# The order of three pieces of TensorE work in the expert stage of a two-layer decoder trunk

## The chip, the cores and the metric

The kernel runs on one core of a Trainium2 chip. The metric is the device time of one execution in microseconds (us), the median of several runs.

## The reference, cut to what matters

Two layers run one after the other, each with attention of four kinds and then a mixture of experts. The part that matters here is the second one: each of 1024 tokens (1024 values wide) goes to two of 32 experts.

```
hid = jax.nn.silu(xb @ w1[e]) * (xb @ w3[e])      # xb: (rows, 1024), w1, w3: (1024, 256)
return hid @ w2[e]                                # w2: (256, 1024)
...
y = jnp.zeros((T, d)).at[buf_tok].add(ybuf * buf_gate[:, None])
```

All data is float32. The tokens of an expert are gathered, multiplied by w1 and w3 (the hidden products), passed through silu and a product, multiplied by w2 (the second products), scaled by a gate and written to rows that are later added up per token.

## The kernel before

Each layer projects its input, runs the attention, routes the tokens, and ends with the expert stage, the function `route_experts`. In it experts are ranked by how many tokens they have, and the work is cut into U = 20 units of 128 token slots. The order is fixed by the string `ORDER = "TTTTTPTTPTPP"`: a T stands for two units, each with one expert of its own in 96 slots and 32 slots of an expert that the two share; a P stands for one unit of two experts with 64 slots each. So a pair of T units uses three experts and a P unit two. The loop over the units is normally run once a layer.

The weights lie in seven sets of buffers (`w13[c]` for w1 and w3, `w2[c]` for w2). The first seven are loaded ahead. After hidden(n) the sets that unit n used for the last time are free, and SyncE (the queue SP) issues the loads of w1 and w3 of the next experts (L2020); it issues w2 of the same experts (L2024) after the second products of that unit. Each wait of SyncE holds all loads behind it.

The engines work on one unit n in this way. The number in brackets is the line under which the profile shows the work.

- GpSimd (POOL) gathers the token rows of a unit to `xg[n % 2]` with an indirect DMA (L2097). The gather of unit n + 2 waits for the transposes of unit n. Behind it in the same queue stands the scatter (L2104) of finished rows.
- TensorE: `transpose_tokens(n)` makes 8 transposes of the gathered rows (L2338) into banks 0 and 1. `hidden(n)` makes 32 or 16 groups of products with w1 and w3 (L2354) into bank 2 or 3. The two transposes of `hid` (L2392) go to bank 4. `expert_rows(n)` makes the second products (L2369) into banks 6 and 7.
- VectorE: `hid` from the silu and the second half of the hidden products (L2850), then `evac_tokens(n + 1)`, two operations that take the transposed tokens from banks 0 and 1 to `xT` and scale them (L2793), then `second_half(n - 1)`, which scales half of the second products into `y_t` (L2803), in this order.
- ScalarE: silu (L2475), `first_half(n - 1)` for the other half of the second products (L2468), and the copy of the transposed `hid` (L2480), in this order.

What TensorE waits for is written out by hand with semaphores: `hidden(n)` waits for its weights, for both operations of `evac_tokens(n)` (`g.to`), and for hid(n - 2). `expert_rows(n)` waits for the copy of the transposed `hid` (`g.ho`), for w2, and for both halves of the rows before (`g.ya`, `g.yv`). `transpose_tokens(n)` waits for its gather (`g.gx`) alone. The order of the pieces on TensorE is that of the loop that the change touches.

Of the kernel before, what the change touches and what calls it, by code (L numbers as in the profile page):

```python
# [278 lines left out]
def keep_busy(pe, s, bank, count, cols=512):  # L279

    for _ in range(count):
        pe.matmul(bank[:, 0:cols], s.ident, s.filler[:, 0:cols], start=True, stop=True)  # L282
# [1617 lines left out]
def route_experts(nc, s, g, layer):  # L1900
# [65 lines left out]

    w13 = [a.rearrange("p (c k n) -> p c k n", c=2, k=KT) for a, _ in weight_sets(s, last_layer)]
    w2 = [a.rearrange("p (k n) -> p k n", k=F // P) for _, a in weight_sets(s, last_layer)]
    y_t = pair_of(6144, D)
    xg = pair_of(8192, D)  # L1970
# [8 lines left out]
    def count(eng):  # L1979
        return eng.snap(s.rounds_done[eng.engine])  # L1980

    def next_round(eng):

        eng.reg_add(s.rounds_done[eng.engine], s.rounds_done[eng.engine], 1)
        eng.wait_ge(g.nr.sem, g.nr.at(layer, 4))
        eng.reg_mov(s.rounds[eng.engine], eng.value_load(s.nrounds[0:1, 0:1], min_val=1, max_val=-(-NT * P // LONG)))

    def passes(eng):
        eng.reg_mov(s.rounds[eng.engine], 1)
        return eng.Fori(0, s.rounds[eng.engine])  # L1990
# [8 lines left out]
    with nc.Block() as block:  # L1999
# [127 lines left out]
        def _(pe):  # L2127
# [116 lines left out]
            def rank_rows():  # L2244
                return rank_slots(bk[0], 0, slice(0, 2 * E), 0)

            def rank_gates():
                rank_slots(bk[6], 0, slice(2 * E, P), 0)
                return rank_slots(bk[6], 1, slice(2 * E, P), 1)
# [80 lines left out]
            with passes(pe):  # L2330
                done = count(pe)

                def transpose_tokens(n):
                    j = n % 2
                    pe.wait_ge(g.gx[j].sem, g.gx[j].at(done, 16 * (n // 2 + 1)))
                    xs = xg[j].rearrange("p (q k) -> p k q", k=KT)
                    for k in range(KT):
                        mm = pe.transpose(bk[k // 4][:, (k % 4) * P:(k % 4 + 1) * P], xs[:, k, :], s.ident[:, :])  # L2338
                    mm.then_inc(g.xt.sem, 1)

                def parts(u):

                    return [(slice(a, b), c) for (c, _), blocks in zip(u.sets, u.slots) for a, b in blocks]

                def hidden(n):
                    u, j = units[n], n % 2
                    for c, use in u.sets:
                        pe.wait_ge(g.w13[c].sem, g.w13[c].at(done, 32 * (use + 1)))
                    pe.wait_ge(g.to.sem, g.to.at(done, 2 * n + 2))
                    if n >= 2:  # L2350
                        pe.wait_ge(g.hd.sem, g.hd.at(done, n - 1))
                    for k in range(KT):
                        for at, c in parts(u):
                            mm = pe.matmul(bk[2 + j][at, 0:2 * F].rearrange("p (c n) -> p c n", c=2), xT[j][:, k, at],  # L2354
                                           w13[c][:, :, k, :], start=(k == 0), stop=(k == KT - 1))
                    mm.then_inc(g.hm.sem, 1)

                def expert_rows(n):
                    u, j = units[n], n % 2
                    pe.wait_ge(g.ho.sem, g.ho.at(done, n + 1))  # L2360
                    for c, use in u.sets:
                        pe.wait_ge(g.w2[c].sem, g.w2[c].at(done, 16 * (use + 1)))
                    if n > 0:
                        pe.wait_ge(g.ya.sem, g.ya.at(done, n))
                        pe.wait_ge(g.yv.sem, g.yv.at(done, n))
                    for b in range(2):
                        for k in range(F // P):
                            for at, c in parts(u):
                                mm = pe.matmul(bk[6 + b][at, :], hidT[j][:, k, at], w2[c][:, k, 512 * b:512 * b + 512],  # L2369
                                               start=(k == 0), stop=(k == F // P - 1))  # L2370
                    mm.then_inc(g.ym.sem, 1)

                def next_slots():

                    pe.wait_ge(g.nv.sem, g.nv.at(done, 6))
                    for i in range(2 * NT):
                        mm = pe.matmul(bk[5][:, 0:P], next_code[:, i, :], next_place[:, i, :], start=(i == 0),
                                       stop=(i == 2 * NT - 1))
                    mm.then_inc(g.nt.sem, 1)

                keep_busy(pe, s, bk[5], 2)
                transpose_tokens(0)
                keep_busy(pe, s, bk[5], 1)
                for n in range(U):
                    hidden(n)
                    if n + 1 < U:
                        transpose_tokens(n + 1)
                    if n > 0:
                        expert_rows(n - 1)
                    pe.wait_ge(g.hd.sem, g.hd.at(done, n + 1))  # L2390
                    for k in range(F // P):
                        mm = pe.transpose(bk[4][:, k * P:(k + 1) * P],  # L2392
                                          hid[n % 2].rearrange("p (q k) -> p k q", q=P)[:, k, :], s.ident[:, :])
                    mm.then_inc(g.ht.sem, 1)
                expert_rows(U - 1)
                next_slots()
                pe.wait_ge(g.t1.sem, g.t1.at(done, 1))
                rank_rows().then_inc(g.p1.sem, 1)

                wait_alone(pe, s, g.ya.sem, g.ya.at(done, U))  # L2400
                rank_gates().then_inc(g.p1.sem, 1)
                next_round(pe)
# [478 lines left out]
def wait_alone(eng, s, sem, value):  # L2881

    reg = s.wait_value[eng.engine]
    eng.reg_mov(reg, value)
    value = eng.snap(reg)
    eng.wait_ge(s.start_sets.sem, 1)
    eng.wait_ge(sem, value)
# [96 lines left out]
```

## Time and profile before

| what | value |
|---|---|
| median of 3 runs | 1816.87 us (1816.65 to 1817.23) |
| the profiled execution | 1815.17 us, span 1813.2 us |
| mean granted TensorE clock | 0.985 |
| TensorE (PE) busy | 1714.0 us, 95% of the span |
| VectorE (DVE) busy | 903.4 us, 50% |
| ScalarE (ACT) busy | 507.6 us, 28% |
| GpSimd (POOL) busy | 337.2 us, 19% |
| transposes of tokens, first layer | from 627.2 to 858.2 us of the span |
| DMA queue of the loads (q1) | 294.11 MB, 40.9% of 16 engines' span |

PE stands for matmul work of TensorE, PEld for its loads of the stationary operand, which overlap it. SPq is the instruction stream of SyncE, which issues loads. The clock is given as a share of full speed. All times in rows are microseconds from the start of the span, except mean durations marked ns. A row of the timeline has the start, the duration from the start of its first instruction to the end of its last, engine, line, operation, the operands by name and size, the count, and in brackets how long the engine was idle before and who released it.

### The profile page before, as it was taken

Reading aid. Unit: us, or ns where it says so; the run is one execution under the profiler, and the core shown is the slowest. Engines: PE = TensorE matmul, PEld = TensorE weight load, DVE = VectorE, ACT = ScalarE, POOL = GpSimd, SP = SyncE. Lnnn points to the kernel's source line nnn. Section 1 sums busy time; section 2 is a strip of 40 time slices with the busy share of each in tenths; the row PEclk is TensorE's granted clock in tenths of the full one; section 3 lists DMA queues with packets and bytes.
Section 4 is the critical chain, followed back from the end, with each engine's and each line's share of the span. In section 5 each row is a group of like instructions: output and inputs, shape, how many; then the busy total and the mean of one; then the engine's idle time right before and its main releaser. Section 6 shows DMA issues by size and latency. Waiting matters only on the chain. (4 is left out here: it accounts for less than half of the span.)

```text
span 1813.2 us, 28927 instructions
## 1 busy us (share of the span) xinstructions
PE 1714.0 (95%) x10790; PEld 928.7 (51%) x10790; DVE 903.4 (50%) x2249; ACT 507.6 (28%) x1276; POOL 337.2 (19%) x336
## 2 busy tenths in 40 slices
PE   8999999999899899999999999899999998999991
PEld 4555556767555433333455555576674554333331
DVE  4645456676766522212476463556676663222124
ACT  2122036666422211111121210566663121111110
POOL 0036611020100111111101563111101001111110
PEclk9999999999999999999999999999999998999996
DMA  9010100203452699999782000002036238999998
GB/s 359 1 70 12 46 1 19 60 24 119 130 212 77 243 414 424 423 420 408 283 301 88 1 25 33 7 14 71 25 117 258 79 115 328 411 423 425 420 394 325
DMA packets 83099, 344.75 MB, mean 190 GB/s; under 512 B 14803, under 2 KB 24979, under 8 KB 58387
## 3 DMA queue, kind: packets, MB, share of 16 engines
q1 hardware_dynamic: 67120, 294.11, 40.9%
q0 software_dynamic: 11520, 33.57, 4.6%
q10 hardware_dynamic: 4320, 15.23, 2.2%
q8 instruction: 88, 1.44, 0.3%
q14 instruction: 51, 0.39, 0.1%
HBM read 313.34 MB, written 37.91 MB: 194 GB/s over the span
## 5 line engine op out<-in xcount | busy, mean ns | idle before, releaser
L599 PE MATMUL banks<-r_win,r_tile 128*128 128x384 f32 (+1 forms) x704 | 245.9, 497 | 0.0
L2354 PE MATMUL banks<-r_win,r_proj 128*32 128x512 f32 (+1 forms) x1104 | 199.6, 599 | 9.0 <-DMA r_proj<-in_w 3.3
L1535 ACT ACTIVATE r_win<-r_win 128x256 f32<-128x256 f32 (+7 forms) x256 | 177.3, 695 | 34.3 <-DVE r_win L1615 19.5
L599 PEld LDWEIGHTS banks<-r_win,r_tile 128*128 128x128 f32 x704 | 132.5, 190 | 97.3 <-issue 32.6
L2850 DVE SCALAR_TENSOR_TENSOR r_proj<-banks,rs,r_proj 128x256 f32<-128x256 f32 x40 | 19.3, 483 | 287.5 <-ACT r_proj L2475 287.5
L2354 PE MATMUL banks<-r_proj 128*32 128x512 f32 (+1 forms) x608 | 155.4, 594 | 0.0
L1422 PE MATMUL banks<-r_win 64*128 64x512 f32 (+3 forms) x704 | 130.3, 488 | 17.8 <-DVE r_win L1595 11.9
L599 PE MATMUL banks<-r_win,r_proj 128*128 128x384 f32 (+1 forms) x384 | 135.7, 496 | 0.0
L1433 PE MATMUL banks<-fixed,r_win 128*128 128x128 f32 x984 | 131.2, 279 | 2.4 <-ACT r_win L1543 2.4
L1433 PEld LDWEIGHTS banks<-fixed,r_win 128*128 128x128 f32 x984 | 105.1, 140 | 46.7 <-issue 35.9
L1452 PE MATMUL banks<-r_win,r_proj 128*64 128x128 f32 x1968 | 126.6, 277 | 0.0
L1543 ACT ACTIVATE r_win<-banks 128x512 f32<-128x512 f32 (+1 forms) x148 | 84.3, 571 | 119.1 <-PE banks L1433 119.1
L880 DVE SCALAR_TENSOR_TENSOR r_proj<-banks,rxs,extra 128x384 f32<-128x384 f32 (+3 forms) x100 | 56.4, 577 | 119.2 <-PE banks L599 119.2
L1452 PEld LDWEIGHTS banks<-r_win,r_proj 128*64 128x64 f32 x1968 | 105.7, 137 | 14.6 <-issue 12.7
L2354 PEld LDWEIGHTS banks<-r_win,r_proj 128*32 128x32 f32 (+1 forms) x1104 | 54.5, 113 | 113.0 <-issue 106.4
L688 ACT ACTIVATE extra<-banks,rxs 128x384 f32<-128x384 f32 (+1 forms) x44 | 23.7, 589 | 307.1 <-PE banks L599 277.9
L2369 PE MATMUL banks<-r_win,r_proj 128*32 128x512 f32 (+1 forms) x552 | 101.7, 595 | 0.7 <-ACT r_proj L2480 0.7
L2354 PE MATMUL banks<-extra,r_proj 128*32 128x512 f32 x288 | 100.5, 600 | 0.0
L599 PEld LDWEIGHTS banks<-r_win,r_proj 128*128 128x128 f32 x384 | 72.4, 190 | 53.4 <-issue 16.8
L2475 ACT ACTIVATE r_proj<-banks,rs 128x256 f32<-128x256 f32 x40 | 19.0, 475 | 280.7 <-PE banks L2354 280.7
L880 DVE SCALAR_TENSOR_TENSOR extra<-banks,rxs,extra 128x384 f32<-128x384 f32 (+1 forms) x88 | 53.5, 628 | 80.0 <-PE banks L599 79.8
L2097 POOL DMA_INDIRECT r_proj<-residual,rs x40 | 40.7, 1019 | 280.1 <-PE banks L2338 222.1
(297 smaller groups left out, 2824.2 us busy)
## 6 DMA issues: line engine op xcount, KB each, us to landing
r_win<-in_w SPq DMA_DIRECT2D x87, 1024.0 KB
r_proj<-in_w SPq DMA_DIRECT2D x54, 1024.0 KB
r_tile<-in_w SPq DMA_DIRECT2D x35, 1024.0 KB
extra<-in_w SPq DMA_DIRECT2D x16, 1024.0 KB
r_win<-in_w_in_quarters SPq DMA_DIRECT2D x16, 768.0 KB, 8.7
r_proj<-in_w_o SPq DMA_DIRECT2D x2, 4096.0 KB, 14.5
residual<-r_tile ACTq DMA_DIRECT2D x16, 512.0 KB, 4.7
r_proj<-expert_rows SPq DMA_DIRECT2D x8, 1024.0 KB, 13.3
```

The source lines that it names most:

```text
L599: mm = pe.matmul(bk[bank_of(G, n)][:, 0:COLS[ph]], rows[:, k, :], w[ph][name][:, k, :], start=(k == 0), stop=(k == HK - 1))
L688: return nc.scalar.activation(out, bk[bank][:, a:b], ACT.Copy, scale=s.rxs[:, t, 2:3])
L880: done = v.scalar_tensor_tensor(out=out, in0=bk[bank_of(G, product)][:, a:b], scalar=s.rxs[:, t, 2:3], in1=kept[row][:, a:b], op0=ALU.mult ...
L1422: mm = pe.matmul(bk[2 * it.j + it.bank + c // 512][:, 0:cw], qT[x][rows, qb * P:(qb + 1) * P], kT[x][rows, at + c:at + c + cw], start=True ...
L1433: mm = pe.transpose(bank[:, b * P:(b + 1) * P], weights[st.slot][:, (at + b) * P:(at + b + 1) * P], s.ident[:, :])
L1452: mm = pe.matmul(O[HD * it.j:HD * (it.j + 1), qb % HALF * P:(qb % HALF + 1) * P], pm[st.m][:, it.kb0 + b, v0:v0 + HD], pT[st.i % 2][:, (it ...
L1535: nc.scalar.activation(p, p, ACT.Exp, bias=top, scale=-1.0, accum_out=den[:, x, it.j, it.qb:it.qb + 1]).then_inc(g.ex.sem, 1)
L1543: nc.scalar.activation(pT[st.i % 2][:, at * P:(at + count) * P], ring_bank("w", (st.i, n))[:, 0:count * P], ACT.Copy).then_inc(g.ra.sem, 1)
L2097: nc.gpsimd.indirect_dma_start(out=xg[n % 2], out_offset=None, in_=s.h_dram, in_offset=bass.IndirectOffsetOnAxis(ap=slot_rows[:, col:col + ...
L2354: mm = pe.matmul(bk[2 + j][at, 0:2 * F].rearrange("p (c n) -> p c n", c=2), xT[j][:, k, at], w13[c][:, :, k, :], start=(k == 0), stop=(k = ...
L2369: mm = pe.matmul(bk[6 + b][at, :], hidT[j][:, k, at], w2[c][:, k, 512 * b:512 * b + 512], start=(k == 0), stop=(k == F // P - 1))
L2850: v.scalar_tensor_tensor(out=hid[j], in0=bk[2 + j][:, F:2 * F], scalar=slot_gates[:, col:col + 1], in1=sil[j], op0=ALU.mult, op1=ALU.mult) ...
```

## The change

In the loop over the units, the second products of unit n - 1 are issued on TensorE ahead of the transposes of the tokens of unit n + 1; before, they came behind them. Nothing else is changed, on no other engine.

```diff
                 keep_busy(pe, s, bk[5], 1)
                 for n in range(U):
                     hidden(n)
+                    if n > 0:
+                        expert_rows(n - 1)
                     if n + 1 < U:
                         transpose_tokens(n + 1)
-                    if n > 0:
-                        expert_rows(n - 1)
                     pe.wait_ge(g.hd.sem, g.hd.at(done, n + 1))
                     for k in range(F // P):
                         mm = pe.transpose(bk[4][:, k * P:(k + 1) * P],
```

## Rows read from the trace of the kernel before

**Rows 1.** The chain of waits in the second layer: start, duration, what it was
```profile
1637.81 3.57 PE banks L2369 x32
...
1661.13 2.11 SPq L2020
...
1724.93 29.96 DMA r_proj<-in_w
```

**Rows 2.** Busy time by stretch; clock, DMA share and GB/s stand last
```profile
646.52:815.96 169.44, 169.44 (x1409) 59.35 (x1405) 37.41 (x60) 20.11 (x42) 28.65 (x28) 1.00 1.01 420
648.00:660.00 12.00, 12.00 (x110) 4.19 (x106) 4.54 (x9) 1.44 (x3) 2.31 (x2) 1.00 0.97 383
1528.00:1540.00 12.00, 11.13 (x99) 3.94 (x92) 1.73 (x3) 0.87 (x3) 0.99 (x1) 1.00 0.99 411
864.00:876.00 12.00, 11.30 (x56) 4.32 (x53) 4.90 (x6) 1.44 (x3) 3.64 (x2) 1.00 0.56 232
```

**Rows 3.** Timeline of TensorE: transposes L2338 and first hidden products, both layers
```profile
646.52 1.16 PE L2338 MATMUL banks<-fixed,r_proj 128*128 128x128 f32 x8
...
815.96 1.15 PE L2338 MATMUL banks<-fixed,r_proj 128*128 128x128 f32 x8
...
824.35 0.63 PE L2354 MATMUL banks<-r_win,r_proj 128*32 128x512 f32 x3 [3.23 <-DMA extra<-in_w]
...
833.05 1.16 PE L2338 MATMUL banks<-fixed,r_proj 128*128 128x128 f32 x8
...
863.00 0.61 PE L2354 MATMUL banks<-r_tile,r_proj 128*64 128x512 f32 x1 [0.57 <-DMA r_proj<-in_w]
...
1539.85 1.16 PE L2338 MATMUL banks<-fixed,r_proj 128*128 128x128 f32 x8
...
1741.77 0.61 PE L2354 MATMUL banks<-r_win,r_proj 128*64 128x512 f32 x1 [1.97 <-DMA r_proj<-in_w]
...
1748.79 1.15 PE L2338 MATMUL banks<-fixed,r_proj 128*128 128x128 f32 x8
...
1755.23 0.61 PE L2354 MATMUL banks<-r_win,r_proj 128*64 128x512 f32 x1 [1.28 <-DMA r_proj<-in_w]
```

**Rows 4.** Timeline of one steady unit, first layer
```profile
731.22 1.16 PE L2338 MATMUL banks<-fixed,r_proj 128*128 128x128 f32 x8
...
732.42 1.29 DVE L2793 TENSOR_TENSOR r_proj<-banks,late_tab 128x512 f32<-128x512 f32 x2
...
735.88 0.50 PE L2392 MATMUL banks<-fixed,r_proj 128*128 128x128 f32 x2
...
736.02 0.75 DVE L2803 TENSOR_SCALAR r_proj<-banks,rs 128x512 f32<-128x512 f32 x1 [2.31 <-PE banks L2369]
...
736.31 0.63 PE L2354 MATMUL banks<-r_win,r_proj 128*32 128x512 f32 x3
```

**Rows 5.** Timeline between hidden(0) and hidden(1), second layer
```profile
1530.30 1.16 PE L2338 MATMUL banks<-fixed,r_proj 128*128 128x128 f32 x8
...
1531.50 1.29 DVE L2793 TENSOR_TENSOR r_proj<-banks,late_tab 128x512 f32<-128x512 f32 x2
1531.60 0.51 PE L2392 MATMUL banks<-fixed,r_proj 128*128 128x128 f32 x2
...
1532.85 1.92 PE L2354 MATMUL banks<-r_win,r_proj 128*32 128x512 f32 x16 [0.74 <-DVE r_proj L2793]
```

**Rows 6.** SyncE's issues of w1 and w3 for unit 16, first layer
```profile
788.03 5.37 SPq L2020 DMA_DIRECT2D extra<-in_w  x2
```

**Rows 7.** The page's list of DMA issues: target, queue, count, size of one
```profile
r_win<-in_w SPq DMA_DIRECT2D x87, 1024.0 KB
```

**Rows 8.** The gathers L2097 of the first layer, from issue to landing
```profile
DMA to landing us min/median/max: 8.2/8.7/9.6
```

## The prediction

> **What bounds the kernel now.** I read the chain of waits first. In the second layer's expert stage it runs through TensorE line after line (hidden products L2354, next tokens' transposes L2338, second products L2369) and changes over to SyncE's issues and weight loads from 1661 us on [rows 1]. So two streams lie close together: TensorE's work, and the expert weights. The busy time by stretch says the same: over the 14 units from 646.52 to 815.96 TensorE is busy in all 169.44 us, while DMA stands at its full share, 420 GB/s [rows 2]. The timeline of TensorE gives the pace: these are the starts of the transposes after hidden(1) and after hidden(15), so a unit takes 169.44 / 14 = 12.10 us [rows 3]. At that pace the transposes of the last tokens would start at 646.52 + 17 x 12.10 = 852.3, and hidden(19) 5.09 us later (736.31 - 731.22 [rows 4]), at 857.4. It starts at 863.00: 5.6 us were lost to weights that landed late, first the 3.23 us ahead of hidden(16), with the slower products right behind it [rows 3]. In the second layer the same sum gives 1539.85 + 17 x 12.10 + 5.09 = 1750.7, against 1755.23: 4.5 us lost [rows 3]. Together 10.2 us (unrounded) of the two stages are waits for weights and what followed on them, all of it from unit 15 on. Everything before is TensorE's own pace.
>
> **What the change does to one unit.** No instruction is added or removed. Now the order on TensorE is: hidden(n), transposes of tokens n+1, second products of n-1, the two transposes of hid n, hidden(n+1). Afterwards the second products come ahead of the token transposes. hidden(n+1) waits for both halves of VectorE's evacuation of the transposed tokens (L2793). Today the second products cover it: VectorE starts at 732.42 and takes 1.29 us, so it has finished at 733.71, and TensorE gets to hidden(n+1) only at 736.31, 2.6 us later [rows 4]. In the new order that cover is gone. Only the two small hid transposes (735.88 to 736.31, 0.43 us [rows 4]) stand between the token transposes and the products that need them.
>
> The trace of before holds this very order once a layer. After hidden(0) there are no second products yet, so the transposes start at 1530.30, VectorE at 1531.50 for 1.29 us, the hid transposes at 1531.60, and hidden(1) at 1532.85, released by VectorE [rows 5]. From the start of the transposes to the next hidden products: 2.55 us. In a steady unit it is 5.09 us, of which 3.57 us are the second products [rows 4, 1], so 1.52 us without them. The stall is 2.55 - 1.52 = **1.03 us**. Put together from VectorE's side it is the same: evacuation starts 1.20 us after the transposes (both in [rows 4] and [rows 5]), runs 1.29 us, and 0.06 us passes until TensorE starts. The row itself shows 0.74 us of idle TensorE. I take that as the lower bound, since its idle is counted from a modelled end, and 1.03 as the value, since it is a difference of starts.
>
> The swap happens for n = 1 to 18 (at n = 0 there are no second products, at n = 19 no further tokens), and each time the next unit's hidden products are late: 18 stalls a layer, 36 in all, 36 x 1.03 = 37.1 us.
>
> **What takes some of it back.** The waits for weights. TensorE reaches hidden(19) 18 x 1.03 = 18.5 us after its ideal time, at 857.4 + 18.5 = 875.9, where the weights let it start at 863.00 already: +12.9 us. In the second layer 1750.7 + 18.5 = 1769.2 against 1755.23: +14.0 us. Sum **+26.9 us**, which is 37.1 - 10.2.
>
> This needs the weights to land no later than today plus that margin of 13 us. The frees of a weight set follow TensorE, so the loads are asked for later, by 11 us for the set of hidden(16), which is freed by hidden(12). Today SyncE has issued its first products' weights by 793.4 [rows 6] and they let TensorE go on at 824.35 [rows 3]: 31 us in the queue. A request that comes 11 us later still finds a backlog of 20, and nothing is lost. Early in a stage the backlog is thin: from 648 to 660 the rate is 383 GB/s instead of 420, so about 1 us is unused [rows 2]. A pair of T units frees three experts, 9 loads of 1024 KB [rows 7], and moves four times 0.52 MB of rows: 11.5 MB, 27 us at 420 GB/s. That is over the 24.2 us that TensorE takes for a pair now and still over the 26.3 us that it would take. The queue will then fill by 1 us a pair instead of 3, and the light unit of a pair (one expert, 10 us of transfers in 13.1 us) can leave it empty for up to 3 us until it has filled. I put the added idle of the queue at 3 to 6 us a layer, half of the margin, and no wait for weights remains. If they all remained, the sum would be +37.1.
>
> **The other edits of order, each at nothing.** The gather of tokens n+2 waits for the transposes of tokens n, so it leaves 3.6 us later in the unit. It lands in 8.2 to 9.6 us [rows 8] and is wanted two units later, 26 us less what the transposes take; if that cover were gone TensorE would wait at the transposes. VectorE is in order, evacuation ahead of its half of the second rows (L2803), which today starts at 736.02, 4.80 us after the transposes start [rows 4]; in the new order it starts 3.57 + 2.5 = 6.1 us after hidden has ended. So these rows and POOL's scatter, queued behind its gather, leave 1.2 us later; TensorE wants the bank 6 us later at the earliest, and the buffer is wanted two units on. SyncE gets the signal for second weights 1.1 us earlier, which can give no more than part of the 10.2 us already counted. ScalarE's order stays. After hidden(19) nothing in the stage changes, and the second layer begins behind it while DMA stands at 0.56 [rows 2], so both delays should carry to the end whole.
>
> **The rivals.** (a) *The stalls end up smaller*: only the idle of 0.74 us counts, 36 x 0.74 - 10.2 = +16.4 us, 1833 us. For it: the printed idle. Against it: the starts. (b) *The waits for weights stay*, because every load is asked for later: +37.1 us, 1854. For it: the thin queue at 648 to 660. Against it: 31 us of backlog later on. (c) *The clock falls.* After the idle of 3.23 us hidden(16) took 833.05 - 824.35 = 8.70 us instead of 7.00 [rows 3]: 36 x 1.70 = 61 us more, 1905 us. Against it: after 0.74 us of idle the granted clock of the stretch is 1.00 [rows 2] and hidden(1) takes 7.00 us; after 1.97 us hidden(18) takes 7.02 [rows 3]. No row has many such gaps one after the other. The Trainium skill (TensorE: Matmul & The Clock Gate, "A second HAM failure mode: psum-queue depth-cycling") tells of a kernel whose short idles between groups of products came often enough to make the clock swing between its two levels; by that page these 36 stalls could bring the time of this rival, and the trace bears it out for one gap of 3.23 us, not for single ones of 0.74 or 1.97. (d) *The weights set the end and the stalls vanish in it*: no change, 1817. Possible only if the transfers, not TensorE, were late by more than 18 us per layer; they are late by 5.6 and 4.5. (e) *The other side, faster*: second weights are asked for 1.1 us sooner and the waits for weights at hidden(16) to hidden(19) go away, while the stall is hidden. At best -10.2 us, 1807. It decides as soon as a stall costs under 10.2 / 36 = 0.28 us, and unit 1 shows 1.03.
>
> **How the numbers follow.** The profiled execution took 1815.17 us (span 1813.2), 1.7 us less than the median of 1816.87. Against its own time the sum gives 1815.2 + 26.9 = 1842.1; against the median, 1843.8. I say 1843.5. Chances: my sum, within about 5 us, 0.71; (a) 0.10; (b) 0.10; (c) 0.04; (d) 0.02; (e) 0.01; something not named 0.02. The range reaches to (a) and most of the way to (b): 1834 to 1852; what lies outside are (c), (d), (e) and the far half of (a) and (b), under 2 in 10. Within 0.2% (3.6 us), about what this kernel's measurement can tell from no change: 0.02; faster 0.02; slower 0.96.
>
> **What would show it.** The starts of the token transposes 13.1 us apart; the next hidden products 2.55 us behind them, released by VectorE's L2793, idle 0.7 us at each, 18 in a layer; no wait for weights at hidden(16) to hidden(19), or short ones; granted clock still 1.00 in the steady stretch; transfers a little under full share in the first units; hidden products 7.00 us as before. It is wrong if the transposes stay near 12.1 us apart, if waits for weights remain, or if the hidden products get longer.

## The result and the profile after

The changed kernel takes 1837.46 us (median of 4 runs, 1835.14 to 1840.19) against 1816.76 us for the kernel before: +20.7 us, a ratio of 1.0109 with an interval of 1.0094 to 1.0125. Run again later it gave 1837.73 us and 1.0112 (1.0097 to 1.0128). It is slower, but by 6 us less than I forecast.

The waits of TensorE in the changed kernel, first rows: who waited for whom, us in total, times, longest.

```profile
PE banks L2354 <- DVE r_proj L2793: 43.7, 40, 1.1
PE banks L1422 <- DVE r_win L1595: 11.9, 14, 0.9
```

The wait for VectorE's evacuation (L2793) now leads the list, with 40 occurrences: 36 new ones and the two that each layer had anyway at its start. Waits of L2354 for loads are no longer in the list. Before, TensorE waited for loads at five hidden products of the two stages; [rows 3] show four of them, the longest 3.23 us.

One steady unit in the timeline of the changed kernel, which answers to [rows 4]:

```profile
728.05 1.16 PE L2338 MATMUL banks<-fixed,r_proj 128*128 128x128 f32 x8
728.26 0.69 ACT L2468 ACTIVATE r_proj<-banks,rs 128x512 f32<-128x512 f32 x1 [3.04 <-PE banks L2369]
729.04 0.40 PE L2392 MATMUL banks<-fixed,r_proj 128*128 128x128 f32 x2
729.24 1.29 DVE L2793 TENSOR_TENSOR r_proj<-banks,late_tab 128x512 f32<-128x512 f32 x2 [3.50 <-PE banks L2338]
729.48 0.38 ACT L2480 ACTIVATE r_proj<-banks 128x256 f32<-128x256 f32 x1 [0.53 <-PE banks L2392]
730.04 1.02 POOL L2097 DMA_INDIRECT r_proj<-residual,rs  x1 [9.95 <-PE banks L2338]
...
730.59 0.63 PE L2354 MATMUL banks<-r_win,r_proj 128*32 128x512 f32 x3 [1.14 <-DVE r_proj L2793]
732.05 1.01 POOL L2104 DMA_INDIRECT expert_rows<-r_proj,rs  x1 [1.00 <-DVE r_proj L2803]
...
741.02 1.17 PE L2338 MATMUL banks<-fixed,r_proj 128*128 128x128 f32 x8
```

The reader should see four things. From the transposes to the next hidden products it is 730.59 - 728.05 = 2.54 us, as between hidden(0) and hidden(1) before [rows 5]. VectorE sits idle for 3.50 us until the transposes release it, and it used to have its work under the second products. The idle of TensorE is 1.14 us. And the unit takes 741.02 - 728.05 = 12.97 us instead of 12.10.

The same by stretch; the granted clock, the DMA share and GB/s stand last, and these rows answer to [rows 2]:

```profile
650.19:819.20 169.01, 154.14 (x1335) 55.04 (x1331) 33.75 (x56) 20.07 (x39) 26.71 (x26) 1.00 1.01 420
648.00:660.00 12.00, 10.86 (x102) 3.90 (x98) 4.10 (x7) 1.19 (x3) 2.39 (x2) 1.00 1.00 386
815.00:865.00 50.00, 45.42 (x340) 16.51 (x334) 9.72 (x16) 6.18 (x12) 7.06 (x7) 1.00 0.96 400
```

From the transposes after hidden(1) to those after hidden(14) TensorE is busy for 154.14 of 169.01 us. The missing 14.9 us are the 13 gaps of 1.14 us. The loads still run at 420 GB/s behind it and fall off only near the end (400). The clock stays at 1.00 through all gaps.

The starts of hidden(1) and hidden(19) of both layers in the changed kernel, for the account by stage:

```profile
639.76 0.63 PE L2354 MATMUL banks<-r_win,r_proj 128*32 128x512 f32 x3 [0.75 <-DVE r_proj L2793]
...
874.11 0.64 PE L2354 MATMUL banks<-r_tile,r_proj 128*64 128x512 f32 x1 [1.15 <-DVE r_proj L2793]
...
1547.69 7.07 PE L2354 MATMUL banks<-r_win,r_proj 128*32 128x512 f32 x64 [0.74 <-DVE r_proj L2793]
...
1782.02 0.64 PE L2354 MATMUL banks<-r_win,r_proj 128*64 128x512 f32 x1 [1.14 <-DVE r_proj L2793]
```

| stretch | before, us | after, us | difference |
|---|---|---|---|
| hidden(1) to hidden(19), first layer | 223.48 | 234.35 | +10.87 |
| hidden(19) of the first to hidden(1) of the second layer | 669.85 | 673.58 | +3.7 |
| hidden(1) to hidden(19), second layer | 222.38 | 234.33 | +11.95 |
| hidden(19) of the second layer to the end of the span | 57.97 | 55.28 | -2.7 |

The start of hidden(1) of the first layer before is 7.00 us ahead of the transposes at 646.52 [rows 3], that is 639.52. The other values before are from [rows 3, 5] and the span.

The +3.7 between the two stages is for the most part TensorE's clock in this one execution. Twice the granted clock fell in the changed kernel where it stayed at 1.00 before. The same work in both kernels, before and then after (L282 are products that only keep TensorE busy), and the clock of the two stretches after, third number from the end:

```profile
892.93 1.88 PE L282 MATMUL banks<-fixed 128*128 128x512 f32 x4
...
1178.03 1.28 PE L1433 MATMUL banks<-fixed,r_win 128*128 128x128 f32 x10 [1.18 <-ACT r_win L1543]
```

```profile
904.18 3.58 PE L282 MATMUL banks<-fixed 128*128 128x512 f32 x4
...
1190.98 2.37 PE L1433 MATMUL banks<-fixed,r_win 128*128 128x128 f32 x10 [1.18 <-ACT r_win L1543]
```

```profile
902.10:906.10 4.00, 2.92 (x11) 1.89 (x12) 2.38 (x5) 1.44 (x3) 0.00 (x0) 0.76 1.00 415
1190.10:1194.10 4.00, 3.12 (x18) 2.82 (x20) 1.57 (x6) 3.45 (x13) 4.00 (x4) 0.60 0.00 0
```

The first fall makes all that follows on TensorE 1.70 us later, the second 1.57 us (with the products behind L1433), together 3.3 of the 3.7 us. In the second profile of the changed kernel the stretch is 671.08 us: there only the second of the two falls has a cost that lasts. In the other experiments below, whose code there is the same, it takes from 668.24 to 673.00 us. Whether the change has a share in it stays open: the three profiled kernels that still wait long for weights in their stages have 668.24 to 669.85 us there, the seven others 670.41 to 673.58 us.

The -2.7 at the end is an effect of the change. In the changed kernel VectorE computes the next rows (L2679) when TensorE releases it; before, it sat 3.61 us until the last scatter had landed. First row before, second row after, from the timeline of VectorE in each kernel:

```profile
1778.24 0.18 DVE L2679 TENSOR_SCALAR r_proj<-banks 128x20 f32<-128x20 f32 x1 [3.61 <-DMA expert_rows<-r_proj,rs]
```

```profile
1802.48 0.18 DVE L2679 TENSOR_SCALAR r_proj<-banks 128x20 f32<-128x20 f32 x1 [1.05 <-PE banks L2240]
```

SyncE's issues of the residual rows ahead of that scatter (L2063, 8 of 512 KB) point to the reason. They took 8.29 us before, when weights had been issued until shortly ahead of them, and 3.79 us after:

```profile
1753.57 8.29 SPq L2063 DMA_DIRECT2D r_tile<-residual  x8
```

```profile
1779.61 3.79 SPq L2063 DMA_DIRECT2D r_tile<-residual  x8
```

### The profile page after: what moved, and what is told of

Its sections match the earlier page's. It is cut to its first block and busy times, and to the rows that moved or that the text cites. A ratio compares the mean times of both kernels' runs of the same rounds, so it can differ in the third digit from the quotient of the medians.

```text
span 1837.3 us, 28927 instructions
## 1 busy us (share of the span) xinstructions
PE 1708.9 (93%) x10790; PEld 928.0 (51%) x10790; DVE 900.4 (49%) x2249; ACT 511.4 (28%) x1276; POOL 339.2 (18%) x336
## 5 line engine op out<-in xcount | busy, mean ns | idle before, releaser
L2354 PE MATMUL banks<-r_win,r_proj 128*32 128x512 f32 (+1 forms) x1104 | 197.9, 594 | 25.4 <-DVE r_proj L2793 25.4
L2354 PE MATMUL banks<-r_proj 128*32 128x512 f32 (+1 forms) x608 | 155.5, 594 | 9.2 <-DVE r_proj L2793 9.2
L1433 PE MATMUL banks<-fixed,r_win 128*128 128x128 f32 x984 | 132.3, 280 | 2.4 <-ACT r_win L1543 2.4
L1433 PEld LDWEIGHTS banks<-fixed,r_win 128*128 128x128 f32 x984 | 106.0, 141 | 46.7 <-issue 36.2
L2354 PEld LDWEIGHTS banks<-r_win,r_proj 128*32 128x32 f32 (+1 forms) x1104 | 53.7, 112 | 130.7 <-issue 99.4
L2793 DVE TENSOR_TENSOR r_proj<-banks,late_tab 128x512 f32<-128x512 f32 x80 | 51.5, 686 | 135.9 <-PE banks L2338 135.9
L2097 POOL DMA_INDIRECT r_proj<-residual,rs x40 | 40.7, 1018 | 385.1 <-PE banks L2338 314.3
L2354 PE MATMUL banks<-extra,r_proj 128*32 128x512 f32 x288 | 98.8, 594 | 2.3 <-DVE r_proj L2793 2.3
```

Source lines behind the costliest of these rows:

```text
L1433: mm = pe.transpose(bank[:, b * P:(b + 1) * P], weights[st.slot][:, (at + b) * P:(at + b + 1) * P], s.ident[:, :])
L2097: nc.gpsimd.indirect_dma_start(out=xg[n % 2], out_offset=None, in_=s.h_dram, in_offset=bass.IndirectOffsetOnAxis(ap=slot_rows[:, col:col + ...
L2793: v.tensor_tensor(xT[j][:, 4 * half:4 * half + 4, :], bk[half].rearrange("p (k n) -> p k n", k=4), bcast(s.gain2[:, 4 * half:4 * half + 4] ...
```

## The experiments

**Without the loads: the old order and the new one.** Inside the loop over the units, w1 and w3 of the 25 experts loaded there come with half of their rows, and the other half of the buffer keeps what an earlier expert left. So the output is not the reference's. Everything else is done in full.

```diff
-                def load_w13(c, e):
+                def load_w13(c, e, kt=KT):
                     for n, name in enumerate(("w1", "w3")):
-                        sp.dma_start(w13[c][:, n], ins[name][layer, e].rearrange("(p k) n -> p k n", k=KT)).then_inc(
+                        sp.dma_start(w13[c][:, n, 0:kt],
+                                     ins[name][layer, e].rearrange("(p k) n -> p k n", k=KT)[:, 0:kt]).then_inc(
                             g.w13[c].sem, 16)
...
                     for c, e in taken:
-                        load_w13(c, e)
+                        load_w13(c, e, KT // 2)
```

In the old order:

> The order of before, but every load of w1 and w3 inside the loop over the units (25 experts a layer) brings only the first half of the rows (the other half of the buffer keeps older weights), so no wait for weights should be left. My theory (the 10.2 us of before were waits for weights, and 2.6 us more at the end came from the last scatter sharing the queue with loads): the time is 1816.8 - 10.2 - 2.6 = 1804 us, units 12.10 us apart all through. Rival (the weights did not set the pace, the slower units from 15 on have another cause): 1815 to 1817.

In the new order:

> The changed order with the same halved loads of w1 and w3. My theory (a stall of 1.14 us of idle TensorE in each of 36 units, less 0.13 us for each change of tile shape that the new order saves, net 0.88 or 1.04 us): with nothing to take it back the time is that of the halved-load kernel in the old order plus 33 us, so about 1836 to 1838, nearly that of the changed kernel with full loads. Rival 1 (the stall is the 1.03 us that I forecast, and more was taken back by the loads): a difference of 37 us. Rival 2 (the changed kernel is still partly held by its loads): it gets faster by 5 us or more, to 1832 or less.

The old order took 1805.93 us, a ratio of 0.9935 (0.9917 to 0.9953), the new one 1839.17 us, 1.0119 (1.0101 to 1.0137), against a kernel before at 1817.3 us in the same session. The old order got 11.4 us faster and the new one did not get faster at all. Between them lie 33.2 us. By stretch, the first row is the old order with the halved loads, the second the new one:

```profile
650.00:810.00 160.00, 160.00 (x1354) 55.80 (x1348) 35.55 (x57) 19.30 (x41) 26.92 (x27) 1.00 0.95 335
810.00:850.00 40.00, 40.00 (x290) 14.18 (x288) 7.70 (x13) 4.65 (x11) 6.05 (x6) 1.00 0.78 288
```

```profile
650.00:810.00 160.00, 145.72 (x1254) 52.38 (x1246) 32.08 (x54) 19.59 (x38) 24.68 (x24) 1.00 0.89 315
810.00:850.00 40.00, 35.97 (x274) 12.96 (x278) 8.07 (x14) 4.63 (x9) 6.81 (x7) 1.00 0.86 309
```

With the loads out of the way the old order keeps TensorE busy without a gap to the end of the stage, and the new one has its gaps everywhere. From hidden(1) to hidden(19) the old order now takes 217.83 and 217.84 us in the two layers, 5.65 and 4.54 us less than before: that is what the waits for weights were worth. The stretch behind the second layer's stage is 2.4 us shorter; 12.8 us in all were expected and 11.4 measured. In the new order the same distance is 234.32 us in both layers, as with full loads. So the waits were worth 10.2 us before, they are worth nothing after, and the swap alone costs 33 us. That speaks for my theory against both rivals of the second expectation: 37 us is more than was measured, and the kernel with the new order isn't held by its loads.

**The second products split around the transposes.**

```diff
                 for n in range(U):
                     hidden(n)
+                    if n > 0:
+                        expert_rows(n - 1, (0,))
                     if n + 1 < U:
                         transpose_tokens(n + 1)
-                    if n > 0:
-                        expert_rows(n - 1)
                     pe.wait_ge(g.hd.sem, g.hd.at(done, n + 1))
...
                     mm.then_inc(g.ht.sem, 1)
+                    if n > 0:
+                        expert_rows(n - 1, (1,))
```

`expert_rows` takes the halves as an argument, waits at the first and signals at the last.

> The second products are split by bank: the first half ahead of the transposes of tokens, the second half behind the two transposes of hid, so that 1.79 us of products lie between the evacuation and the next hidden products. My theory (the loss is VectorE's evacuation without cover): no idle TensorE released by the evacuation, units 11.84 us apart where shapes agree (two changes of tile shape less than before), and since the loads then set the end, the time of before, 1812 to 1817 us, with more waiting for weights at the last units (about 18 us over both layers). Rival (any second products ahead of the token transposes cost, through the later gather, scatter or second rows): 1830 us or more.

It took 1817.71 us, a ratio of 1.0002 (0.9993 to 1.0012): no difference from before. By stretch, from the transposes after hidden(1) to those after hidden(14), then the wait ahead of hidden(16) of the first layer in the timeline:

```profile
650.58:804.06 153.48, 153.48 (x1334) 54.82 (x1330) 34.97 (x56) 18.68 (x39) 26.64 (x26) 1.00 1.01 420
```

```profile
826.04 1.08 PE L2354 MATMUL banks<-r_win,r_proj 128*32 128x512 f32 x3 [5.75 <-DMA extra<-in_w]
```

No gap is left, and units of one kind lie 11.77 us apart, less than the 12.10 of before. But at hidden(16) TensorE now waits 5.75 us for the weights instead of 3.23 [rows 3]; in the second layer 6.80 instead of 1.07 us. All that TensorE gains it waits out. In this kernel half of the second products come ahead of the token transposes, the gather leaves later too, and nothing is lost: the rival falls. What costs is the evacuation without cover.

**The split order with halved loads** (the same part left out as above):

> The split order with halved loads of w1 and w3 inside the loop. My theory (the split order is faster on TensorE by two changes of tile shape a unit, 0.33 us, and only the weights hide it in the full kernel): 1805.9 less 13 x 0.33 and 5 x 0.1 to 0.2 us a layer, about 1796. Rival (the shorter spacing is an effect of the profile, or is lost elsewhere): 1804 to 1806.

It took 1798.48 us, a ratio of 0.9898 (0.9883 to 0.9914), where the old order with the same loads stood at 1805.93 us in a session whose kernel before was as fast within 0.3 us. From hidden(1) to hidden(19) it takes 213.31 and 213.32 us, 4.5 us a layer less than the old order with these loads. So 7.5 us of pace are real and the weights hide them in the full kernel; 10 were expected.

**Half of the evacuation.** In the new order, hidden products wait for one operation of VectorE first, and for the second one halfway.

```diff
-                    pe.wait_ge(g.to.sem, g.to.at(done, 2 * n + 2))
+                    pe.wait_ge(g.to.sem, g.to.at(done, 2 * n + 1))
...
                     for k in range(KT):
+                        if k == KT // 2:
+                            pe.wait_ge(g.to.sem, g.to.at(done, 2 * n + 2))
                         for at, c in parts(u):
```

> The changed order, but the hidden products wait only for the first of the two evacuation operations, and for the second one ahead of the fifth of the eight steps. My theory: the idle of 1.14 us falls by one operation, about 0.62 us, to 0.5 us, units 12.35 us apart; 18 x 0.28 = 5 us a layer are then about what the waits for weights take back, so 1813 to 1819 us. Rival (the stall is not the evacuation's length but the order or a later signal): 1830 us or more.

It took 1819.75 us, a ratio of 1.0010 (0.9998 to 1.0022), just above what I expected and 18 us faster than the changed kernel. Two neighbouring units in its timeline:

```profile
713.66 1.16 PE L2338 MATMUL banks<-fixed,r_proj 128*128 128x128 f32 x8
715.61 0.63 PE L2356 MATMUL banks<-r_proj 128*32 128x512 f32 x3 [0.55 <-DVE r_proj L2795]
...
726.05 1.16 PE L2338 MATMUL banks<-fixed,r_proj 128*128 128x128 f32 x8
727.99 0.63 PE L2356 MATMUL banks<-r_win,r_proj 128*32 128x512 f32 x3 [0.55 <-DVE r_proj L2795]
```

(L2356 and L2795 are L2354 and L2793 of the other kernels.) The idle falls from 1.14 to 0.55 us with one operation less to wait for, and the units lie 12.39 us apart. The two operations take 1.29 us, so the stall falls by nearly the length of the one that is no longer waited for. The loads just keep up here: no hidden products wait for weights, but from hidden(19) to the first load of expert rows (L2079) it is 24.58 us, so the 2.6 us of the end are not given back. That fits a time just above the forecast.

**The swap in some units only.** `early` takes the place of the fixed order: the second products go ahead of the transposes where it is true, behind them where not.

```diff
                     hidden(n)
+                    early = n < 10
+                    if n > 0 and early:
+                        expert_rows(n - 1)
                     if n + 1 < U:
                         transpose_tokens(n + 1)
-                    if n > 0:
+                    if n > 0 and not early:
                         expert_rows(n - 1)
```

> The swap is made only for n below 10, that is at n = 1 to 9; from n = 10 on the order is that of before. My theory (each swap costs a net 0.88 us of TensorE's pace, and the waits for weights of 5.6 and 4.5 us at the last units give back what they can): 9 x 0.88 = 7.9 us a layer, less 5.6 and 4.5, and up to 2.6 us from the last scatter, so +3 to +6 us, 1820 to 1823. Rival 1 (nothing is taken back): +16, 1833. Rival 2 (waits for weights stay as long as the order is mended later, the loads having moved back too): over +12.

It took 1821.99 us, a ratio of 1.0026 (1.0017 to 1.0035), +4.5 us for 18 swaps. Without anything taken back they would cost 16. In the trace no wait for weights is left, and hidden(1) to hidden(19) takes 225.73 and 225.72 us, 7.9 us more than the old order without the loads, which is 9 x 0.88. Both rivals are excluded: waits for weights did go away, though the loads had moved back with the first ten units.

With `early = n >= 16`:

> The swap is made only at n = 16, 17 and 18, behind the longest wait for weights, which is ahead of hidden(16). My theory: 3 x about 1 us a layer, of which only the waits behind it (0.6 us in the first layer; 2.0 and 1.3 us in the second) are taken back, so +2 us, 1819, with the wait of about 3 us ahead of hidden(16) in the first layer kept. Rival (any stall anywhere in the stage is taken back alike): 1817.

It took 1818.18 us, a ratio of 0.9994 (0.9985 to 1.0004): the six swaps are within what the time can tell, and the time decides nothing between 1817 and 1819. The trace does for the place of the waits. In the first layer:

```profile
827.64 1.07 PE L2354 MATMUL banks<-r_win,r_proj 128*32 128x512 f32 x3 [3.75 <-DMA extra<-in_w]
...
842.44 0.63 PE L2354 MATMUL banks<-r_win,r_proj 128*32 128x512 f32 x3 [1.14 <-DVE r_proj L2796]
...
868.54 0.64 PE L2354 MATMUL banks<-r_tile,r_proj 128*64 128x512 f32 x1 [1.14 <-DVE r_proj L2796]
```

The wait ahead of hidden(16) stays, 3.75 us, since no stall comes before it, and the three stalls behind it add up. hidden(19) starts 226.2 us after hidden(1) in this kernel, against 223.5 before. In the second layer waits of 1.97 and 1.28 us lay behind the three swaps [rows 3], and there the same distance is 222.44 us against 222.38: all three stalls are paid back.

**The changed kernel again.**

> The changed kernel once more, for a second profile of it. My theory: spacing of the units and idle of 1.14 us as before, the stage between the two expert stages shorter than the 673.6 us of the first profile if that length came from TensorE's clock in it (669 to 672), and a median of 1835 to 1839. Rival (the later start of the second layer's first stage is a lasting cost of the change): 673 to 674 us again.

1837.73 us, and the stages repeat to 0.02 us: hidden(1) to hidden(19) takes 234.34 and 234.32 us. The stretch between the stages is 671.08 us instead of 673.58, so 2.5 us of what it had more in the first profile aren't a lasting cost. 1.7 of these 2.5 us are the clock, as I had supposed: the first fall comes earlier in this profile (0.68 from 895.25 to 899.25 us), where it delays nothing that follows. Over 888 to 1500 us as a whole the granted clock reads 0.99 in both and 1.00 before, too coarse to show it. The second fall is there again: 0.67 from 1191 to 1195 us.

## Why the prediction was right, and what it missed

**The stall of 1.03 us a swap.** Right. From the transposes to the next hidden products it is the 2.54 us that the start of the stage had shown, at all 36 places. The idle that the profile prints is 1.14 us there, not the 0.74 us of [rows 5]: between hidden(0) and hidden(1) the hid transposes had to wait for hid, which VectorE finished at 1531.54, and started 1.30 us after the token transposes, in the steady unit 0.99 us after them. VectorE sets the end either way, so the difference of starts was the right price, and rival (a), which took the printed idle, was a wrong reading.

**No gain on TensorE from the order itself.** Here the sum was off. I took 3.57 and 7.00 us for the second and the hidden products in either order. Back to back they take 741.02 - 730.59 = 10.43 us, not 10.57: the token transposes (tiles of 128 x 128) no longer come between two groups of products of one tile shape (128 x 32). Where neighbouring units are of different kinds, 5 of 18 swaps a layer, nothing is saved: there the transposes lie 13.13 us apart instead of 12.98. So a swap costs a net 0.88 or 1.03 us. 36 x 1.03 - 26 x 0.14 = 33.4 us, and measured are 33.2 us with halved loads and 10.87 + 11.95 + 10.2 = 33.0 us from the stages. The step that failed is the one that took over every duration outside the stall unchanged, because no instruction is added or removed; it misses 3.7 us.

**What the waits for weights take back, 10.2 us.** Right in size and in place. They vanish from the profile, the stages of the old order without them are 5.65 and 4.54 us shorter, and the swap before and behind hidden(16) behaves as it should. Of the first layer's 5.6 us, 1.70 are not a wait but hidden(16) itself, at a granted clock of 0.82 and 0.75 in the two stretches of 4 us from 823 us on. Rival (b), that they stay, did not happen. The idle of the queue that I put at 3 to 6 us a layer was smaller: none over 13 units (420 GB/s), and 400 instead of 420 GB/s from 815 to 865 us, by my estimate 2.4 us.

**The end of the stage.** Missed. I wrote that both delays carry to the end whole. The later stage finds the queue empty, the residual rows and the last scatter pass sooner, and 2.6 us come back behind the second layer's stage: from hidden(19) to the first load of expert rows (L2079) it is 23.94 us before, 21.39 after, 21.38 in the kernel with the swaps at n below 10, and 23.97 in the split kernel, which still waits for its weights. That the loads are the cause is shown by the old order with halved loads: there it is 21.37 us too, without any swap, and with the new order and half of the evacuation, where the queue is still full, it is 24.58. With this the sum is 37.1 - 3.7 - 10.2 - 2.6 = +20.6 us, and +20.7 was measured. Both missed terms pull the same way, and they are the 6 us that the forecast was too high.

**The clock.** Rival (c) did not come in the expert stages: 13 gaps of 1.14 us in 169 us, one each 13 us, leave it at 1.00, its upper level of 2.4 GHz. This is what no row of before could show. The Trainium skill's page (TensorE: Matmul & The Clock Gate, "A second HAM failure mode: psum-queue depth-cycling") describes a kernel where short idles were enough; these gaps were not. Where the clock did fall, outside the stages (0.76 and 0.60 above), it cost 1.70 and 1.57 us each, the size that hidden(16) had shown. A single idle does not tell when: ahead of L1433 it is 1.18 us in both kernels, and the clock fell in one of them.

**The side issues.** Counted from the start of hidden(n), the gather leaves 12.43 us on instead of 9.00, 3.4 us later where I had reckoned 3.6, and the scatter 0.9 us later where I had 1.2. TensorE waits for neither. VectorE's operation on the second rows comes right behind the evacuation and makes nobody wait. Rivals (d) and (e) needed stalls hidden by the loads; the loads hid 10 of 33 us.

## What to carry to other kernels

Work that lies between a producer's input and its consumer on one engine is cover for the engine between them: before moving it, find the place in the same trace where the cover is already missing (here the first unit of the loop), and take the difference of starts there. A stall that is added ahead of a wait for loads is paid back up to the size of that wait, one behind it isn't; and an engine that gets faster ahead of such a wait gains nothing. Pieces of one tile shape put side by side save a little each time, but only where the engine, and not the loads, sets the end.

## What the runs showed of the hardware

Each change of tile shape between 128 x 32 products and 128 x 128 transposes costs TensorE about 0.15 us: a steady unit has four such changes and takes 12.10 us; with two of them and no gap it takes 11.77 us, which is 0.165 us for each, and back to back the products save 0.14 us. Between 128 x 64 and 128 x 32 products a change costs about as much, since nothing is saved there. I had not expected the order of pieces to matter by itself. And the length of SyncE's issues goes with how full the queue is: the same 8 issues took 8.29 us before and 7.48 us in the split kernel, which both wait for weights, and 3.79 us in the changed kernel. A fall of TensorE's clock where work is waiting costs some 1.5 to 2.2 us: 1.70 at hidden(16) before, 1.70 and 1.57 between the stages after, and 2.2 and 1.5 us at hidden(16) of the two layers in the split kernel, where the clock stood at 0.50 in a stretch of 4 us.
